# Two attentions of a hybrid diffusion step: probabilities turned as they leave the exponential, the division put on the product with the values, and B's turned probabilities in the banks of their scores

**Profiler page.** How to read it: one execution, slowest core, us unless ns; L and a number is a source line. 1 busy time by engine, 2 the same in 40 slices (tenths; PEclk the granted TensorE clock), 3 DMA queues, 4 the chain that set the end, 5 groups by cost and what they waited for, 6 DMA issues and landing times.

```text
span 1673.1 us, 25460 instructions
## 1 busy us (share of the span) xinstructions
PE 1539.0 (92%) x7703; PEld 1170.0 (70%) x7704; DVE 1011.1 (60%) x1596; ACT 723.4 (43%) x1067; POOL 677.4 (40%) x741
## 2 busy tenths in 40 slices
PE   7899788889989999999988999999999999999991
PEld 2688687788879999984544666666666666666660
DVE  2766688666666546544764666666666655655554
ACT  2523344334433222211213666666666656655550
POOL 1645276322214223310263444455545445444440
PEclk9899899989999999999999999999999999999996
DMA  9320100000016546527146888999999999999975
GB/s 329 107 100 4 38 1 1 1 1 1 1 28 175 151 135 217 151 75 263 39 189 232 325 264 308 326 347 348 341 325 360 336 338 329 352 329 330 333 246 201
DMA packets 126850, 333.71 MB, mean 199 GB/s; under 512 B 21156, under 2 KB 76584, under 8 KB 102056
## 3 DMA queue, kind: packets, MB, share of 16 engines
q1 hardware_dynamic: 104552, 288.09, 46.7%
q0 software_dynamic: 21440, 42.04, 10.3%
q10 hardware_dynamic: 784, 2.65, 0.4%
HBM read 316.54 MB, written 47.95 MB: 218 GB/s over the span
## 4 chain that ended last, share of the span: by engine, by line
PE 35%; DMA 15%; DVE 2%; issue 1%; SPq 1%; ACT 1%; ACTq 0%; DVEq 0%; POOL 0%; POOLq 0%
DMA mem<-in_w_e 14%; PE psum L2294 9%; PE psum L2275 5%; PE psum L2277 5%; PE psum L2276 5%; PE psum L1813 4%; PE psum L1675 2%; PE psum L2283 2%; PE psum L2033 1%; DMA sums<-mem,si 1%; PE psum L2301 1%; SPq L2201 1%; PE psum L1834 0%; DVE e_wlo L2389 0%; ACT e_whi L1989 0%
## 5 line engine op out<-in xcount | busy, mean ns | idle before, releaser
L2389 DVE TENSOR_TENSOR e_wlo<-mem,e_whi 128x2048 fp32r<-128x2048 f32 x140 | 314.6, 2289 | 173.0 <-ACT e_whi L1989 172.9
L1989 ACT ACTIVATE e_whi<-mem 128x2048 fp32r (+1 forms) x140 | 260.5, 1908 | 102.4 <-SPq L2194 83.5
L2231 POOL TENSOR_TENSOR held<-nhalf 1x1 f32<-1x1 f32 x206 | 143.4, 696 | 296.2 <-ACT mem L2349 144.0
L2294 PE MATMUL psum<-mem 128*128 x560 | 253.3, 595 | 10.8 <-ACT mem L2357 10.6
L2275 PE MATMUL psum<-e_whi,e_xhi 128*128 128x512 f32 x560 | 228.2, 407 | 2.9 <-DVE e_xlo L2397 2.9
L2277 PE MATMUL psum<-e_wlo,e_xhi 128*128 128x512 f32 x560 | 222.2, 397 | 0.0
L2276 PE MATMUL psum<-e_whi,e_xlo 128*128 128x512 f32 x560 | 222.1, 397 | 0.0
L2294 PEld LDWEIGHTS psum<-mem 128*128 128x128 f32 x560 | 101.0, 190 | 114.4 <-issue 114.2
L1561 POOL TENSOR_TENSOR w_lo<-mem,w_hi 128x1024 fp32r<-128x1024 f32 x30 | 77.9, 2618 | 158.6 <-ACT w_hi L1505 158.6
L2275 PEld LDWEIGHTS psum<-e_whi,e_xhi 128*128 128x128 f32 x560 | 105.8, 189 | 25.8 <-issue 2.4
L2277 PEld LDWEIGHTS psum<-e_wlo,e_xhi 128*128 128x128 f32 x560 | 105.5, 188 | 25.6
(11 more groups left out here) (329 smaller groups left out, 3300.4 us busy)
## 6 DMA issues: line engine op xcount, KB each, us to landing
mem<-in_w_e SPq DMA_DIRECT2D x192, 1024.0 KB, 10.7
mem<-in_w_mod SPq DMA_DIRECT2D x24, 1024.0 KB, 10.6
mem<-in_w_in SPq DMA_DIRECT2D x16, 512.0 KB, 4.7
sums<-mem SPq DMA_DIRECT2D x10, 512.0 KB, 5.4
mem<-sums SPq DMA_DIRECT2D x10, 512.0 KB, 6.2
mem<-in_x_sample SPq DMA_DIRECT2D x8, 512.0 KB, 11.7
mem<-in_w_in SPq DMA_DIRECT2D x2, 2048.0 KB, 8.3
mem<-in_w_oa SPq DMA_DIRECT2D x8, 512.0 KB, 5.8
```

Source lines behind the costliest of these rows:

```text
L1989: act.activation(wHi13[b][:, a].rearrange("p k n -> p (k n)"), raw, ACT.Copy).then_inc(se["h13"], 1)
L2231: pool.tensor_tensor(held[:, c:c + 1], nhalf[0:1, 0:1], nhalf[0:1, 0:1], ALU.add)
L2294: mm = pe.matmul(pY[:, c * 512:(c + 1) * 512], gT[:, f, :], rows_.rearrange("p o w -> p (o w)"), start=(f == 0), stop=(f == 1))
L2389: dve.tensor_tensor(wLo13[b][:, a].rearrange("p k n -> p (k n)"), raw, wHi13[b][:, a].rearrange("p k n -> p (k n)").bitcast(F32), ALU.subt ...
```

**Starting point.**

| what | value |
|---|---|
| device time, median of 3 runs | 1676.45 us (1675.06 to 1679.13) |
| span of the profiled execution, first to last instruction | 1673.1 us |
| TensorE busy over the span | 1539.0 us, 92% |
| VectorE busy | 1011.1 us, 60% |
| ScalarE busy | 723.4 us, 43% |
| attention A, first scores to last scores issued | 182.8 to 289.6 us |
| attention B, first scores to last scores issued | 338.9 to 489.1 us |
| TensorE busy from 185 to 315 us | 112.56 of 130 us, granted clock 0.99 |
| TensorE busy from 370 to 498 us | 113.52 of 128 us, granted clock 0.99 |
| VectorE busy in the same two stretches | 97.60 and 85.53 us |
| DMA share in the same two stretches | 0.03 and 0.03 |

**Task.**

```python
def block_attention(q, k, v, scale):
    ...
    def one_block(q_blk):
        sc = jnp.einsum('bkgqd,bksd->bkgqs', q_blk, k).astype(jnp.float32) * scale
        p = jax.nn.softmax(sc, axis=-1).astype(v.dtype)
        return jnp.einsum('bkgqs,bksd->bkgqd', p, v)
...
    o_a = block_attention(qa.reshape(b, KV_A, H_A // KV_A, s, HD_A), ka_all, va_all, HD_A ** -0.5)
...
    o_b = block_attention(qb_full[:, :, None], kb, vb, (NOPE_B + ROPE_B) ** -0.5)
...
    merged = jax.nn.sigmoid(g_a) * (o_a @ lw['w_oa']) + jax.nn.sigmoid(g_b) * (o_b @ lw['w_ob'])
    return merged @ lw['w_out'], ctx_out
```

**Patch.** Probabilities are no longer divided before they are turned. The turn waits for the exponential. The product with the values has its two operands exchanged, so that its result has queries on partitions; VectorE multiplies this 128x128 result by the reciprocal row sum into one of two new SBUF tiles (`on`), and TensorE turns that tile back into the place where it stood (`turn_o`), one tile after the product; ScalarE copies it out as before. VectorE copies three turned blocks and ScalarE two, where it was four and one. In B the score tiles alternate between banks 0 and 1, and 2 and 3; the turned probabilities of a tile go to the banks of its own scores, and the next head's projection, its sums of squares and its turned rotary part go to banks 4 and 5. The waits follow: in B scores now wait for the copies of the turned tile before last, and the sums of squares wait for the next head's query parts (`qe`, `ql`).

```diff
@@ -821,7 +821,8 @@
         NP = len(pr)
         pT = mem.at(at[-1], 5, LAT)
         pTc = mem.at(at[-1] + 2560, P)
-        names = ("S", "nm", "exp", "ri", "pn", "T", "TeV", "TeA", "O", "Oe", "C", "Ce") + (
+        on = [mem.at(M_SC + 8000 + P * b, P) for b in range(2)]
+        names = ("S", "nm", "exp", "ri", "T", "TeV", "TeA", "O", "on", "OT", "Oe", "Ce") + (
             ("Z", "qc", "sq", "ss", "ms", "rs", "iv", "q", "QT", "qe", "ql", "kh", "kl", "mx") if mla else
             ("qh", "ql", "rp", "rc", "rq", "rd", "rm", "rr", "rx", "ws"))
         s = {n: nc.alloc_semaphore(name=f"s_{kind}_{n}") for n in names}
@@ -829,11 +830,13 @@
         TILES = [(h, t) for h in range(nh) for t in range(NT)]
         N = len(TILES)
 
-        pSq = bank(7)[:, P:P + NT]
+        pZ2 = psum[:, 2048:3072].rearrange("p (a c) -> p a c", a=2)[:, :, 0:320]
+        pQT = psum[:, 2048:2048 + TOK]
+        pSq = bank(4)[:, 320:320 + NT]
 
         def score_tile(n):
 
-            b = int(TILES[n][1] != 2) if mla else n % 2
+            b = n % 2
             if TILES[n][1] == 0:
                 return psum[:, 1024 * b:1024 * b + P]
             return psum[:, 1024 * b:1024 * (b + 1)].rearrange("p (a c) -> p a c", a=2)[:, :, 0:320]
@@ -842,6 +845,16 @@
 
             p = pr[n % NP]
             return p[:, 0:P] if TILES[n][1] == 0 else p.rearrange("p (a c) -> p a c", a=2)
+
+        def turned(n):
+
+            b = 2 * (n % 2) if mla else 4
+            return bank(b)[:, 0:3 * P], bank(b + 1)[:, 0:2 * P]
+
+        def out_tile(n):
+
+            t = TILES[n][1]
+            return pC if t == 0 else pO[:, (t - 1) * P:t * P]
 
         def late(n):
 
@@ -864,13 +877,13 @@
             @block.tensor
             def _(pe):
                 def project(h):
-                    project_mla(pe, h, pQ).then_inc(s["Z"], 1)
+                    project_mla(pe, h, pZ2).then_inc(s["Z"], 1)
 
                 def square_sums(h):
 
                     pe.wait_ge(s["sq"], h)
-                    if h >= 2:
-                        pe.wait_ge(s["Ce"], h - 1)
+                    pe.wait_ge(s["qe"], 2 * h - 1)
+                    pe.wait_ge(s["ql"], 2 * h - 1)
                     for t in range(NT):
                         mm = pe.matmul(pSq[:, t:t + 1], hz[:, t * P:(t + 1) * P], onec, start=True, stop=True)
                     mm.then_inc(s["ss"], 1)
@@ -878,9 +891,8 @@
                 def turn_q(h):
 
                     pe.wait_ge(s["q"], h)
-                    pe.wait_ge(s["exp"], NT * h - 2)
                     for t in range(NT):
-                        tr = pe.transpose(pZ[:, t * P:(t + 1) * P], hq[:, t * P:(t + 1) * P], ident[:, :])
+                        tr = pe.transpose(pQT[:, t * P:(t + 1) * P], hq[:, t * P:(t + 1) * P], ident[:, :])
                     tr.then_inc(s["QT"], 1)
 
                 def rope_rows(t):
@@ -903,12 +915,9 @@
                             pe.wait_ge(s["kl"], h)
                     elif t == 0 and h >= 2:
                         pe.wait_ge(s["ql"], h - 1)
-                    if mla and t == 2:
-                        if h + 1 < nh:
-                            pe.wait_ge(s["qe"], 2 * h + 1)
-                            pe.wait_ge(s["ql"], 2 * h + 1)
-                    elif mla and n:
-                        pe.wait_ge(s["exp"], n - 1 if t == 3 else n)
+                    if n >= 2 and mla:
+                        pe.wait_ge(s["TeV"], n - 1)
+                        pe.wait_ge(s["TeA"], late(n - 2))
                     elif n >= 2:
                         pe.wait_ge(s["exp"], n - 1)
                     tok = slice(t * P, (t + 1) * P)
@@ -927,13 +936,14 @@
                 def turn_p(n):
 
                     h, t = TILES[n]
-                    pe.wait_ge(s["pn"], n + 1)
-                    if n >= 1:
+                    pe.wait_ge(s["exp"], n + 1)
+                    if n >= 1 and not mla:
                         pe.wait_ge(s["TeV"], n)
                         if n >= 2:
                             pe.wait_ge(s["TeA"], late(n - 1))
                     for j in range(1 if t == 0 else 5):
-                        tr = pe.transpose(pT_ps[:, j * P:(j + 1) * P], pr[n % NP][:, j * P:(j + 1) * P], ident[:, :])
+                        out = turned(n)[j // 3][:, j % 3 * P:j % 3 * P + P]
+                        tr = pe.transpose(out, pr[n % NP][:, j * P:(j + 1) * P], ident[:, :])
                     tr.then_inc(s["T"], 1)
 
                 def values(n):
@@ -944,31 +954,35 @@
                     if t == 0:
                         if h:
                             pe.wait_ge(s["Ce"], h)
-                        if mla and h + 1 < nh:
-                            pe.wait_ge(s["ms"], h + 1)
                         if not mla and 1 <= h <= NT:
                             pe.wait_ge(s["rc"], h)
-                        pe.matmul(pC, v[:, 0, :], pTc, start=True, stop=True).then_inc(s["C"], 1)
+                        pe.matmul(pC, pTc, v[:, 0, :], start=True, stop=True).then_inc(s["O"], 1)
                         return
                     pe.wait_ge(s["TeA"], late(n))
                     if t == 1 and h:
 
                         pe.wait_ge(s["Oe"], h)
                     for j, kt in enumerate(KEY_TILES):
-                        mm = pe.matmul(pO[:, (t - 1) * P:t * P], v[:, kt, :], pT[:, j, (t - 1) * P:t * P],
+                        mm = pe.matmul(out_tile(n), pT[:, j, (t - 1) * P:t * P], v[:, kt, :],
                                        start=(j == 0), stop=(j == 4))
-                    if t == NT - 1:
-                        mm.then_inc(s["O"], 1)
-
-                for n in range(N + lag + 1):
+                    mm.then_inc(s["O"], 1)
+
+                def turn_o(n):
+
+                    pe.wait_ge(s["on"], n + 1)
+                    pe.transpose(out_tile(n), on[n % 2], ident[:, :]).then_inc(s["OT"], 1)
+
+                for n in range(N + lag + 2):
                     if n < N:
                         h, t = TILES[n]
                         scores(n)
                         if mla and h + 1 < nh and t == 0:
                             project(h + 1)
+                    if n > lag + 1:
+                        turn_o(n - lag - 2)
                     if lag <= n < N + lag:
                         turn_p(n - lag)
-                    if n > lag:
+                    if lag < n < N + lag + 1:
                         values(n - lag - 1)
                     if n < N and mla and h + 1 < nh and t == 1:
                         square_sums(h + 1)
@@ -983,13 +997,13 @@
 
                     act.wait_ge(s["Z"], h)
                     two = lambda v: v.rearrange("p (a c) -> p a c", a=2)
-                    act.activation(two(hz), pQ, ACT.Copy).then_inc(s["qc"], 1)
-                    act.activation(two(q_of(h)[0]), pQ, ACT.Copy, scale=qk_gain).then_inc(s["qe"], 1)
+                    act.activation(two(hz), pZ2, ACT.Copy).then_inc(s["qc"], 1)
+                    act.activation(two(q_of(h)[0]), pZ2, ACT.Copy, scale=qk_gain).then_inc(s["qe"], 1)
 
                 def take_rope(h):
 
                     act.wait_ge(s["QT"], h)
-                    act.activation(q_of(h)[2], pZ[:, 0:TOK], ACT.Copy).then_inc(s["qe"], 1)
+                    act.activation(q_of(h)[2], pQT, ACT.Copy).then_inc(s["qe"], 1)
 
                 def take_rows(t):
 
@@ -1011,23 +1025,28 @@
 
                     t = TILES[n][1]
                     act.wait_ge(s["T"], n + 1)
-                    act.activation(pT[:, 4, (t - 1) * P:t * P], pT_ps[:, 512:640], ACT.Copy).then_inc(s["TeA"], 1)
-
-                for n in range(N + lag + 1):
-                    if not mla and lag <= n < N + lag and TILES[n - lag][1]:
+                    act.activation(pT[:, 3:5, (t - 1) * P:t * P], turned(n)[1].rearrange("p (j q) -> p j q", j=2),
+                                   ACT.Copy).then_inc(s["TeA"], 1)
+
+                def take_o(n):
+
+                    h, t = TILES[n]
+                    if t in (0, NT - 1):
+                        act.wait_ge(s["OT"], n + 1)
+                    if t == 0:
+                        act.activation(oT[:, h, 0:P], pC, ACT.Copy).then_inc(s["Ce"], 1)
+                    if t == NT - 1:
+                        act.activation(oT[:, h, P:TOK], pO, ACT.Copy).then_inc(s["Oe"], 1)
+
+                for n in range(N + lag + 2):
+                    if mla and n > lag + 1:
+                        take_o(n - lag - 2)
+                    if lag <= n < N + lag and TILES[n - lag][1]:
                         take_p(n - lag)
                     if n < N:
                         softmax(n)
-                    if mla and lag <= n < N + lag and TILES[n - lag][1]:
-                        take_p(n - lag)
-                    if n > lag:
-                        h, t = TILES[n - lag - 1]
-                        if t == 0:
-                            act.wait_ge(s["C"], h + 1)
-                            act.activation(oT[:, h, 0:P], pC, ACT.Copy).then_inc(s["Ce"], 1)
```

(34 more changed lines are left out.)

**Effect.** Run time went up by 1.0%.

The changed kernel takes 1696.26 us (median of 4 runs, 1690.17 to 1697.75), the one before 1677.79 us (4 runs, 1675.06 to 1680.03) beside it. The ratio is 1.0103, 95% interval 1.0082 to 1.0123: the change costs 17.3 us, between 13.8 and 20.6.

A forecast was written before the change was run, and what follows sets the result against it. Both attentions were taken as bound by TensorE's in-order stream and its waits: A about 0, B plus 9 us (seven heads cost 12, the last gains 3 to 4, drain costs 1), giving 1685 us, range 1669 to 1696 us.

The forecast's parts named there:

- A with its drain: Attention A: 14.7 us of idle goes, 5.6 us of output turns and 8 us of waits come; sum about 0 with longer drain.
- B, seven heads that project: Attention B's heads that also project the next head: three new stalls in each, costing 12 us over seven heads.
- B, last head and drain: End of attention B: the last head, which projects nothing, gains 3 to 4 us from alternating banks; the drain costs 1 us.
- a head of B at 21.1 us for 19.4: Attention B: old TensorE work, five output turns and three stalls make a head 21.1 us where it took 19.4 us.
- 17.3 us of old TensorE work: Attention B: TensorE work of a head carried over from the kernel before, put at 17.3 us.
- three stalls: Each head of B: sums of squares wait 1.1 us, tile 3's scores 0.9 us, the division behind the rotary remainder 1.0 us.
- the 8.0 us of waits for the exponential: Attention B: scores wait for the previous exponential, 8.0 us of idle in 128 us; alternating banks remove this wait.
- The 14.7 us of waiting before the turns: Attention A: TensorE idle before the probability turns, nearly all behind the division; claimed to go, 14.7 us.
- the 8 us forecast for new waits: Attention A: waits for VectorE's division and for the output copy before the rotary rows, about 1 us a head, 8 us.
- The drain: Attention A's end after its last scores: forecast to be longer, with no size of its own, inside a sum about 0.
- The case for a faster kernel: Both attentions: stalls overlap better, A keeps 14.7 us less 5.6 us, B its 8 us; kernel 1664 us; chance of faster 0.22.

**Why the prediction was wrong.**

**The main cause, outright.** The change is slower because TensorE, which runs attention B in order, now waits four times a head for VectorE, 3.1 us in all where it waited 1.7 us before, and turns five outputs more, 0.7 us: a head of B takes 21.43 us at full clock for 19.31. Three of the four waits can be moved away. With the sums of squares in another bank, the rotary remainder behind one division, and GpSimd's key split started after VectorE's small multiplication, a head took 18.73 us and the kernel 1673.3 us, 0.9977 times the kernel before (0.9961 to 0.9993), with all of the added work still in it. The order of the waits made the loss; the added turning alone did not.

**Where the 2.1 us of a head come from.** With only B's old banks put back, a head took 20.71 us: the division behind the product, the output turns and the collision with GpSimd cost 1.4 us there. With only the sums of squares put back to bank 7, and the new banks kept for all else, it took 20.33 us: those new banks win 0.4 us. The sums of squares in bank 4, behind the next head's query remainder, cost the remaining 1.1 us.

**Direction right, size too small.** Slower was forecast, at 1685 us with an upper end of 1696; measured were 1696.3 us (1690.2 to 1697.8). The median lies 0.3 us above that end, less than its four runs differ among each other; the sum itself is the larger miss, with 17.3 us over the kernel before by the ratio where 9 were forecast. It splits as follows.

| term | forecast | measured |
|---|---|---|
| A with its drain | 0 | -1.9 us |
| B, seven heads that project | +12 | +16.2 (135.72 to 151.91 us) |
| B, last head and drain | -2 to -3 | -0.7 (25.30 to 24.61 us) |
| remainder, stages the change does not touch | 0 | +3.7 |

The last row is what the ratio leaves over the measured stages; the interval of the ratio is plus or minus 3.4 us, about as much, so no cause can be read from it.

**The step that failed: a head of B at 21.1 us for 19.4, and with it the 12 us of the seven heads.** It was summed from 17.3 us of old TensorE work, 0.7 us of output turns and "three stalls" of 1.1, 0.9 and 1.0 us. Two things are wrong in it: the list of the stalls, whose errors cancel, and the old work.

First, there are four stalls. The three that were named came where they were said to, with 0.86 us before the sums of squares, 0.70 before tile 3's scores and 0.77 before tile 4's output turn, 2.33 us where 3.0 were forecast. The fourth, 0.76 us before the next head's first scores, was not in the sum: there the copy of turned blocks stands behind a multiplication of one column by one column, which took 1.31 us for 0.16 because GpSimd was in its 1.81 us key remainder. With GpSimd's start moved, and nothing else, the head took 20.43 us for 21.43. All four make 3.09 us, so that the sum of the stalls came out right is luck.

Second, the old work was too low. A head of the kernel before takes 19.31 us and waits 1.66 us in it, which leaves 17.65 us and not 17.3; and its rhythm is 19.3 us, where 19.4 had the slower first head in it. That is why the head grew by 2.1 us and not by 1.7. No row shows 17.3 us, and how it was reached is open. One trap was there: the 8.0 us of waits for the exponential between 370 and 498 us hold 2.6 us of the last head, while a head in steady rhythm waits 0.99 us for it, so that an average over that stretch takes too much off each head.

The row for the fourth stall stood in the trace of the kernel before. Its small multiplication had a median of 0.159 us and a longest of 2.169 us, behind GpSimd's split of a weight block in the last head (timeline before, GpSimd and VectorE):

```profile
484.83 2.34 POOL L1071 TENSOR_TENSOR w_lo<-mem,w_hi 128x1024 fp32r<-128x1024 f32 x1 [19.65 <-ACT w_hi L1040]
485.02 2.17 DVE L1173 TENSOR_TENSOR small<-small 128x1 f32<-128x1 f32 x1
```

On the Trainium skill's page SBUF — State Buffer, section "SBUF: two separate sides", VectorE and GpSimd share a port pair that is "an exclusive lock, not a bandwidth split", which a VectorE operation with two SBUF inputs contends for against a GpSimd operation that reads SBUF. The traces agree: both operations fit that description, and the small one ended 0.02 us after the large one.

**A term left out: the clock.** The prediction took the rhythm of full-clock heads for all seven. In the changed kernel two heads ran at a mean granted clock of 0.92 and took 22.4 and 22.6 us for 21.4, 2.1 us together; in the kernel before the second to seventh head all ran at 1.00. The seventh head fell to 0.92 as well and still took 21.5 us, since GpSimd splits no keys in it and its fourth wait is missing.

**Mis-sized: the last head.** It was to gain 3 to 4 us from scores that alternate between banks, less 1 us of drain, and gained 0.7. Before, it waited 2.6 us for exponentials and 2.5 us for divided probabilities; after, 2.4 us for the division and 1.6 us for copies. In both kernels GpSimd splits two weight blocks of some 2.35 us in this head and holds the same small multiplication twice, for 2.17 and 0.89 us before and for 1.25 us each time after.

**A: close, with two terms off against each other.** The 14.7 us of waiting before the turns went. Of the 8 us forecast for new waits 2.6 us came while scores were still running (1.3 before output turns, 1.3 before the rotary rows). The drain, named in the forecast without a size of its own, cost 2.6 us, 12.3 us from the last scores to the next stage for 9.7, and 2.1 us of this are waits for the division.

**The case for a faster kernel, wrongly added.** It had A keep its 14.7 us less 5.6 us of turns, and B its 8 us, and came to 1664 us. Taken off 1676.5 us these terms give 1659 us.

**What I blamed after the result, and what became of it.** That the new banks as a whole were to blame was my first theory. It fell: the alternating banks win 0.4 us a head, and of the new banks only that of the sums of squares costs anything.

**What to carry to other kernels.**

An item taken out of the chain before an operation (here the division ahead of the turn) goes back in somewhere else: look at what stands ahead of it in its engine's program, at each tile of the period, and not only at its own duration. A sum of the right size does not prove its items: here three stalls forecast too long hid a fourth. Where a wait is dropped that gave another engine slack, walk through one full period of all queues, GpSimd's included. A cure can measure as nothing, or worse, only because a second stall stands behind the first: moving the rotary remainder was worth 0.0 us alone and 0.6 us after GpSimd's split had been moved.

**What the runs showed of the hardware.**

A VectorE multiplication of 128x1 by 128x1 in SBUF took 0.16 us alone and up to 1.77 us when it started 0.05 us after a GpSimd subtraction of 128x768 (2.17 us behind one of 128x1024); VectorE's maximum over PSUM, running across the start of the same kind of subtraction at 423.13 us, kept its 0.81 us.

The granted clock fell inside B without a long idle of TensorE ahead of it. In the kernel with the two moves on VectorE and GpSimd, one head shows it (windows):

```profile
399.83:407.00 7.17, 7.14 (x55) 6.93 (x55) 3.88 (x10) 2.75 (x8) 3.26 (x3) 1.00 0.01 3
407.00:409.00 2.00, 1.17 (x11) 1.20 (x11) 0.68 (x1) 0.70 (x2) 0.00 (x0) 1.00 0.00 0
409.00:410.00 1.00, 1.00 (x6) 1.00 (x6) 0.58 (x3) 0.00 (x0) 0.64 (x1) 0.70 0.00 0
410.00:411.00 1.00, 1.00 (x5) 1.00 (x5) 0.00 (x0) 0.00 (x0) 0.52 (x1) 0.50 0.00 0
411.00:412.00 1.00, 1.00 (x7) 0.96 (x6) 0.40 (x1) 0.18 (x1) 0.00 (x0) 0.50 0.00 0
412.00:413.00 1.00, 1.00 (x6) 0.92 (x5) 0.70 (x3) 0.53 (x2) 0.00 (x0) 0.59 0.00 0
413.00:414.00 1.00, 0.62 (x5) 0.51 (x4) 0.96 (x3) 1.00 (x3) 0.00 (x0) 1.00 0.00 0
```

It goes to the lower level (1.2 of 2.4 GHz) for some 3 us, after a wait of 0.86 us and a row of matmuls with one output column each (the sums of squares, from 407.83 us), and the head takes 21.1 us for 19.8.

The other kernels fit this. In the four kernels whose sums of squares come behind that wait of 0.86 us, the clock fell within 3 us of the start of the sums in 11 of 24 heads (second to seventh of each profiled execution: 3 in the changed kernel, 5 with the rotary remainder moved alone, 1 with GpSimd's split moved alone, 2 with both). In the four whose sums come without a wait, it fell in none of 24: the kernel before, that with B's old banks, that with only the sums of squares moved, and that with all three moves. So taking away this wait also kept the clock. Whether the idle time itself or something that goes with it is the cause, and why one head falls and the next, with the same instructions and waits, does not, is open.

In the kernel with the rotary remainder moved alone the clock also fell at the start of four heads, each behind the wait of 1.74 us before the first scores. There six of the seven heads that project ran at means of 0.74 to 0.92, and B took 188 us for 176.5, though a head at full clock took the same 21.43 us as in the changed kernel.
